# Opposite row halves for the two score components, alternating value products, and modulation sums in packed pieces

## What was changed

The second block's query and key weight columns are laid out by head on the host, so that tile t of q and k holds head t, its first component on partitions 0 to 63 and its second on 64 to 127. The two score matmuls of an item then use opposite halves of the rows; before, both used the same half. The value products of the first block's window attention go in another order, so that consecutive ones write opposite halves of the output partitions. The modulation sums are formed in two steps: six matmuls with 32 columns of ones, each over 512 columns, write them to groups of 32 partitions of two banks; ScalarE copies them to SBUF; eight matmuls against columns of the identity matrix turn them to the partitions. VectorE adds the bias in two instructions where it was one. The first step stands ahead of the last up-projection unit.

```diff
@@ -733,9 +736,9 @@
                         def values(a):
                             n, g = ITEMS[a]
                             pe.wait_ge(pt_done, a + 1)
-                            for hh in range(GROUP):
-                                for b in range(0 if n else 1, 2):
-                                    half, tile = hh // 2, hh % 2
+                            for tile in range(2):
+                                for b, half in itertools.product(range(0 if n else 1, 2), range(2)):
+                                    hh = 2 * half + tile
                                     r = slice(64 * half, 64 * half + 64)
                                     ins = pe.matmul(ps[r, 6, tile * P:(tile + 1) * P],
                                                     vtok[:, n - 1 + b, 64 * g:64 * g + 64], pt[:, hh, b, :],
@@ -1441,6 +1444,9 @@
                 c_col = sb(st, "c_col", [P, 3, 8])
                 b_ada = sb(st, "b_ada", [P, 2 * ADA_BLOCKS])
 
+                of_parts = [ada[:, 0, 0:T], ada[0:64, 0, T:2 * T]]
+                part_banks = [ps[:, 4, :], ps[0:64, 5, :]]
+
                 with nc.Block() as block:
                     @block.sync
                     def _(sp):
@@ -1561,12 +1567,23 @@
                                 chunk(2 * i + (peeled + n), first_u + n * per, i * turns, (peeled + n) % 2)
                         chunk(last - 1, last_u - per, 0, (last - 1) % 2)
                         for n in range(ups):
+                            if n == ups - 1:
+
+                                pe.wait_ge(down_free, 2 * (last - 1))
+                                pe.wait_ge(ada_used, ADA_BLOCKS)
+                                for b in range(ADA_BLOCKS // 2):
+                                    g = slice(32 * (b % 4), 32 * (b % 4) + 32)
+                                    ins = pe.matmul(ps[g, 4 + b // 4, :], ones[:, 0:1].to_broadcast([P, 32]),
+                                                    ada_sums[:, b * T:(b + 1) * T], start=True, stop=True)
+                                ins.then_inc(ada_parts, 1)
                             go_up(last, last_u + n, 0, n)
-                        pe.wait_ge(down_free, 2 * (last - 1))
-                        pe.wait_ge(ada_used, ADA_BLOCKS)
-                        for n in range(2 * ADA_BLOCKS):
-                            ins = pe.matmul(ps[:, LAST_DOWN_BANK, n:n + 1], ada_sums[:, n * P:(n + 1) * P], ones[:, 0:1],
-                                            start=True, stop=True)
+                        pe.wait_ge(ada_kept, 2)
+                        for at, part in enumerate(of_parts):
+                            rows = 128 if at == 0 else 64
+                            for m in range(NB):
+                                c = 16 * at + rows // 32 * m
+                                ins = pe.matmul(ps[:, 6, c:c + rows // 32], part[:, m * P:(m + 1) * P],
+                                                ident[0:rows, 0:rows:32], start=True, stop=True)
                         ins.then_inc(ada_full, 1)
                         pe.wait_ge(hid_lo_done, last)
                         pe.wait_ge(gt_free, last + 1)
@@ -1639,6 +1656,10 @@
                             round_unit(act, last_u + n + ahead)
                             if n == 1:
                                 gate(last, last_u + n, 0)
+                            if n == ups - 1:
+                                act.wait_ge(ada_parts, 1)
+                                for part, bank in zip(of_parts, part_banks):
+                                    act.activation(part, bank, ACT.Copy).then_inc(ada_kept, 1)
                         hidden(last, last % 2)
                         for n in range(last_u + ups + ahead, total + 2):
                             round_unit(act, n)
@@ -1736,9 +1757,12 @@
                         raised(last, last_u + 3, 0)
                         hidden_rest(last, last % 2)
                         dve.wait_ge(ada_full, 1)
-                        Count(dve, mod_read).done(
-                            tt(mod[:, bass.ds(l * (2 * ADA_BLOCKS), 2 * ADA_BLOCKS)], ps[:, LAST_DOWN_BANK, 0:2 * ADA_BLOCKS],
-                               b_ada[:, :], ALU.add))
+                        for at, n in ((0, 16), (16, 8)):
+                            there = l * (2 * ADA_BLOCKS) + at
+                            dst, b, src = mod[:, there:there + n], b_ada[:, at:at + n], ps[:, 6, at:at + n]
+                            (step if at == 0 else Count(dve, mod_read)).done(
+                                tt(dst.rearrange("p (g m) -> p g m", m=NB), src.rearrange("p (m g) -> p g m", m=NB),
+                                   b.rearrange("p (g m) -> p g m", m=NB), ALU.add))
                         multiplied(dve, last_u + ups + 1)
                         df.done(tt(x[:, 0:4, :], x[:, 0:4, :], ps[:, 0:4, :], ALU.add))
                         if mixes:
@@ -2221,11 +2245,10 @@
                             else:
                                 pe.wait_ge(vt_done, 4)
                                 pe.wait_ge(rope_done, 16)
-                            r = slice(64 * (hd % 2), 64 * (hd % 2) + 64)
                             for c in range(2):
-                                t = 4 * c + hd // 2
-                                ins = pe.matmul(ps[:, 4 + c, 0:(n + 1) * P], q[r, t, n * P:(n + 1) * P],
-                                                k[r, t, 0:(n + 1) * P], start=True, stop=True)
+                                r = slice(64 * c, 64 * c + 64)
+                                ins = pe.matmul(ps[:, 4 + c, 0:(n + 1) * P], q[r, hd, n * P:(n + 1) * P],
+                                                k[r, hd, 0:(n + 1) * P], start=True, stop=True)
                             ins.then_inc(s_full, 1)
 
                         def probs(i):
@@ -2842,6 +2865,8 @@
         ins[n] = f[n]
     for n in ("w_ada", "w_in", "conv_w_out", "w_o", "w_ff1", "w_ff2"):
         ins[n + "2"] = s2[n]
+    by_head = s2["w_in"][:, 2 * D:4 * D].reshape(D, 2, 2, HEADS2, HD).transpose(0, 1, 3, 2, 4).reshape(D, 2 * D)
+    ins["w_in2"] = np.concatenate([s2["w_in"][:, 0:2 * D], by_head, s2["w_in"][:, 4 * D:]], axis=1)
     return {n: np.ascontiguousarray(a) for n, a in ins.items()}
 
 
```

More of the change, by code:

```diff
@@ L13 @@
 from contextlib import ExitStack, contextmanager
+import itertools
 import math
@@ L500, in build @@
         ada_full = sem("ada_full")
+        ada_parts = sem("ada_parts")
+        ada_kept = sem("ada_kept")
         spill = nc.dram_tensor("x_spill", (P, KD * T), F32, kind="Internal").ap()
```

## The program it belongs to

```python
# first block, twice: sliding-window attention, 8 query heads on 2 key heads
s = jnp.einsum("bnqkgd,bnskd->bnkgqs", qb, kb) * (HEAD_DIM ** -0.5)
...
o = jnp.einsum("bnkgqs,bnskd->bnqkgd", p / denom, vb)
...
x = x + (jax.nn.silu(gt) * up) @ w_ffn_out[i]

# second block, once
mod = (jax.nn.silu(c) @ w_ada[l] + b_ada[l])[:, None, :]        # 6 x 1024 sums over 1024
sh1, sc1, g1, sh2, sc2, g2 = jnp.split(mod, N_MOD, axis=-1)
...
q = q.reshape(B, T, 2, N_HEADS, HEAD_DIM)                       # two components, 8 heads, 64 wide
k = k.reshape(B, T, 2, N_HEADS, HEAD_DIM)
# causal, in 128-query blocks
a = probs(q1, k1) - lam * probs(q2, k2)
out = einsum(a, v)
```

## The kernel as it stood

| | before |
|---|---|
| time, median of 3 runs | 2692.42 us (2692.24 to 2693.31) |
| the profiled execution | 2697.19 us, span 2695.3 us |
| TensorE matmul (PE) busy | 2592.0 us, 96% of the span |
| TensorE weight load (PEld) busy | 2048.7 us, 76% |
| VectorE (DVE) busy | 1458.0 us, 54% |
| GpSimd (POOL) busy | 1120.6 us, 42% |
| ScalarE (ACT) busy | 931.7 us, 35% |
| mean busy share of the 16 DMA engines on the largest queue | 29.8% |
| granted TensorE clock, mean | 0.978 |

### Profiler output for the unedited kernel

One profiled execution on the slowest core, in us unless ns is written; L12 is line 12 of the kernel. 1 busy time (PEld: TensorE's weight loads), 2 busy tenths in 40 slices (PEclk: granted clock), 3 DMA queues, 4 the chain that ended last, 5 costly groups with the idle time before them and its releaser, 6 DMA issues. The chain is left out here.

```text
span 2695.3 us, 32138 instructions
## 1 busy us (share of the span) xinstructions
PE 2592.0 (96%) x12614; PEld 2048.7 (76%) x12614; DVE 1458.0 (54%) x1810; ACT 931.7 (35%) x1322; POOL 1120.6 (42%) x504
## 2 busy tenths in 40 slices
PE   7999999999999999999999999899999998799997
PEld 5777778788888887778778888687777676588886
DVE  8884334843335885434563334589745573533333
ACT  5333443322223433343332222343344432322222
POOL 4334334354443433334354443367942233344442
PEclk9999999999999999999999999799999998799998
DMA  5222223343333322222343333232221112222231
GB/s 174 75 63 83 74 75 94 119 147 125 125 109 112 101 71 79 75 71 86 95 156 125 125 125 118 61 125 80 77 86 48 47 40 94 75 94 95 94 95 48
DMA packets 226763, 253.40 MB, mean 94 GB/s; under 512 B 9168, under 2 KB 203088, under 8 KB 226384
## 3 DMA queue, kind: packets, MB, share of 16 engines
q1 hardware_dynamic: 226320, 251.19, 29.8%
q10 hardware_dynamic: 320, 0.52, 0.1%
HBM read 246.96 MB, written 4.19 MB: 93 GB/s over the span
## 5 line engine op out<-in xcount | busy, mean ns | idle before, releaser
L218 POOL TENSOR_TENSOR sb_w_lo<-sb_raw,sb_w_hi 128x1024 fp32r<-128x1024 f32 x402 | 982.3, 2455 | 1384.9 <-ACT sb_w_hi L213 1383.0
L240 PE MATMUL ps<-sb_a_hi,sb_w_hi 128*128 128x512 f32 x1472 | 604.3, 411 | 23.8 <-DVE sb_w_lo L218 10.7
L213 ACT ACTIVATE sb_w_hi<-sb_raw 128x1024 fp32r<-128x1024 f32 x404 | 422.8, 1056 | 571.4 <-PE ps L242 498.0
L241 PE MATMUL ps<-sb_a_lo,sb_w_hi 128*128 128x512 f32 x1472 | 586.6, 399 | 0.0
L242 PE MATMUL ps<-sb_a_hi,sb_w_lo 128*128 128x512 f32 x1472 | 585.7, 398 | 0.0
L240 PE MATMUL ps<-sb_b_hi,sb_w_hi 128*128 128x512 f32 x960 | 381.7, 398 | 8.9 <-PEq L190 4.4
L241 PE MATMUL ps<-sb_b_lo,sb_w_hi 128*128 128x512 f32 x960 | 380.4, 396 | 0.0
L242 PE MATMUL ps<-sb_b_hi,sb_w_lo 128*128 128x512 f32 x960 | 380.0, 396 | 0.0
L240 PEld LDWEIGHTS ps<-sb_a_hi,sb_w_hi 128*128 128x128 f32 x1472 | 279.1, 190 | 124.5 <-issue 39.7
L242 PEld LDWEIGHTS ps<-sb_a_hi,sb_w_lo 128*128 128x128 f32 x1472 | 279.3, 190 | 68.7
L241 PEld LDWEIGHTS ps<-sb_a_lo,sb_w_hi 128*128 128x128 f32 x1472 | 279.7, 190 | 64.4 <-issue 2.6
(11 more groups left out here) (387 smaller groups left out, 2829.6 us busy)
## 6 DMA issues: line engine op xcount, KB each, us to landing
sb_raw<-in_w_in_dram SPq DMA_DIRECT2D x148, 512.0 KB, 3.8
sb_raw<-in_w_ffn_in_dram SPq DMA_DIRECT2D x88, 512.0 KB, 4.9
sb_raw<-in_w_ff_dram SPq DMA_DIRECT2D x64, 512.0 KB, 3.9
sb_ada<-in_w_ada_dram SPq DMA_DIRECT2D x48, 512.0 KB, 4.6
sb_raw<-in_w_ffn_out_dram SPq DMA_DIRECT2D x44, 512.0 KB, 3.9
sb_raw<-in_w_mix_o_dram SPq DMA_DIRECT2D x16, 512.0 KB, 3.5
sb_raw<-in_w_conv_o_dram SPq DMA_DIRECT2D x8, 512.0 KB, 3.7
sb_raw<-in_w_attn_o_dram SPq DMA_DIRECT2D x8, 512.0 KB, 3.5
```

Source lines behind the costliest of these rows:

```text
L213: act.activation(w_hi[:, s, :], raw[:, s, :], ACT.Copy).then_inc(hi_done[s], 1)
L218: pool.tensor_tensor(w_lo[:, s, :], raw[:, s, :], w_hi[:, s, :].bitcast(F32), ALU.subtract)\
L240: pe.matmul(out, wh, hi, start=first and i == 0, stop=False)
L241: pe.matmul(out, wh, lo, start=False, stop=False)
```

## Expected

TensorE, busy 96% of the span, was taken to bound the kernel in all three places. Savings of 19 + 8 + 7 = 34 us, less about 2 for added waits, gave 2692.4 - 32 = 2660 us, range 2652 to 2673.

## On the chip

Run time went down by 1.0%.

The time fell from 2692.86 us to 2667.28 us (medians of four runs each; 2692.24 to 2697.54 before, 2666.57 to 2668.92 after). The measured ratio is 0.9895, with a 95% interval of 0.9882 to 0.9907, so the gain is 25.6 us by the medians, 28.3 by that ratio and 25 to 32 by its interval. The profiled execution after took 2668.92 us.

The account below looks back on a forecast made before the run.

Parts of the forecast that it names:

- Scores of the second block: Second block's attention: 128 score records taking 44.78 us, put on alternating row halves, were to give up 19 us.
- the allowance for what a pair does not hide: Second block's scores: a pair hides its last matmul less well than a run of eight, so 19 us, not 22.
- The softmax chain starts at the end of the scores, so it should follow: Second block's attention: the chain on VectorE and ScalarE should move with the scores rather than hold TensorE back.
- 2 us for added waits: Second block's attention: about 2 us taken off the summed gain for added waits on the probabilities.
- Value products of the window attention: Window attention: alternating two column groups was to bring 0.096 us a record to about 0.06, saving 8 us.
- The floor of 0.06 us a record: Value products: the time per record that two alternating column groups should reach, against 0.096 before.
- Modulation sums: Two stages: the new form, about 4 us a stage, was to save 3.5 us a stage, 7 in both.
- the lower clock behind the one-column matmuls: Behind each stage's modulation sums: a slower-clock tail put at 1.5 us, expected to be mostly gone.
- The way to slower: Second block's attention: VectorE's chain becomes the limit, TensorE idles, its clock falls, 2698 us; slower by over 0.2%: 0.02.

## Afterwards

### Why the prediction held its range and direction, and missed the sizes of its parts

The main cause of the gain is overlap in TensorE's array. Matmuls that use half of its rows or columns, put next to each other on opposite halves, share their time, and TensorE sets the end. Two score matmuls of 512 columns took 1.98 us on the same half of the rows and 1.13 us on opposite halves. With the score layout alone the kernel fell from 2696.24 to 2682.38 us, with the new modulation sums alone to 2685.46, and the value products give up 5.8 us of TensorE's busy time (21.6 to 15.8). The whole change took 2692.86 us to 2667.28. The forecast was 2660, with a range from 2652 to 2673.

The Trainium skill says of this, in "TensorE: Matmul & The Clock Gate", part 3 on packing small matmuls, that small matmuls on different row groups, and likewise on different column groups, run concurrently. The traces agree, with 1.98 to 1.13 us for rows and 21.6 to 15.8 us of busy time for columns.

Point by point:

- Scores of the second block, 19 us taken, as somewhat less than half of 44.78. It was 17.0 us. By the timelines each 128 columns of a pair save 0.21 us and about 0.28 us of a pair stays, so the allowance for what a pair does not hide was too small; 1.8 of the 44.78 us were also pairs at a lower clock (2.72 and 3.19 us where the others take 1.98).
- "The softmax chain starts at the end of the scores, so it should follow": this step failed, and 2 us for added waits was too little. Some of its steps are timed by other work. TensorE's idle time before the transposes of the probabilities rose from 9.7 to 14.5 us with the score layout alone, and by the medians 13.9 of the 17.0 us reached the end (10 to 19 by the interval). In the heads in the middle of the attention it is GpSimd's subtraction, which forms the low part of a weight unit: it follows ScalarE's rounding of that unit, which begins ahead of the scores, and a VectorE instruction of 0.17 us in the softmax lasts until it ends, 1.45 us before the change and 1.64 after. With the subtraction cut to one column a head's four items save 2.10 us, nearly the full 2.13 of their columns, where they save 1.89 with it whole. In the last three weight units of the attention five score pairs worth 2.98 us save nothing. Without the long subtraction they save 0.6 us there, and the trace shows the softmax starting directly behind VectorE's other work and not behind the scores. How the loss divides there with all work in place is open.
- The Trainium skill's page "SBUF — State Buffer", in "Who interferes with whom", states a lock of this kind: VectorE in a two-port mode, which tensor_scalar can take, and GpSimd share a port pair, and the later one is blocked until the first is done. The trace agrees: the held instruction, a tensor_scalar, begins behind GpSimd's and ends within 0.03 us of it.
- Value products of the window attention, 8 us taken, 5.8 us of busy time measured, and in the trace the stage with them is shorter by as much (twelve runs of 16 records, each 0.49 us shorter). The floor of 0.06 us a record was too low: 15.8/224 is 0.07, and the 0.01 over 224 records is the 2.2 us that is missing. No kernel was timed with this part alone.
- Modulation sums, 7 us taken, 9.1 us by the traces and 10.8 in the timed kernel (7 to 16 by its interval). The packed sums and the turn take 1.9 us each, 3.8 a stage where about 4 was taken. What was undersized is the rest: the lower clock behind the one-column matmuls, put at 1.5 us a stage and counted only in part, went wholly (0.73 before and 1.00 after in the first 6.9 us), and no wait was added.
- The way to slower, VectorE's chain as the limit with a fall of the clock, did not come. The waits before the transposes grew by 4.2 us in the whole change, and the mean clock of the attention shows no trend: 0.96 before, 0.94 in the profile after and 0.97 with the scores alone.

That the total lies only 7 us from the forecast is in part luck. The scores with their waits and the value products were put too high, by about 3 and 2 us, and the sums too low by 2 to 4.

The parts add up to 13.9 + 10.8 = 24.7 us where they were timed alone, and with 5.8 for the value products to 30.5. The whole measured 25.6, with an interval of 25 to 32; the parts agree with it no closer than that.

### What to carry to other kernels

Where matmuls use half the rows or half the columns, lay the data out so that neighbours in program order use opposite halves, and price the gain from a group in the same trace that alternates already, with the part of a pair that does not shrink (here 0.28 us) taken off. Before you count a faster TensorE stage in full, ask of each step it waits for what starts it: a step that hangs on another engine's work, begun earlier, gives part of the gain back as a wait. Here a long run of one-column matmuls cost its own 6.9 us and had a lower clock behind it, and wide moving data with a short turn did better.

### What the runs showed of the hardware that was not expected

GpSimd's subtraction of weight units, an engine busy 42% of the span and never the one TensorE is put down as waiting for in the attention, costs that stage dearly: with it cut to one column over 30 units the kernel took 2681.11 us against 2694.80, 13.7 us less, with the old scores. TensorE's waits before the transposes, which end with VectorE, fell from 9.7 to 3.0 us; the other 7 us are not divided between VectorE and the clock. VectorE's instructions that read the scores from PSUM kept their time beside it (1.22 us for the maximum over 512 columns of both components, with the subtraction whole and cut). The lower clock that the kernel before shows in the attention (mean 0.96, and 0.91 in its last three units) was absent there: 1.00 in the mean and in those units.
